# Eight-core attention and state-space layer: another order of VectorE's work inside attention, and the output projection's first weight tiles moved into the attention stage

## The edit

Six edits. In attention:

1. The diagonals stand behind chunk 1 and no longer behind chunk 0.
2. Parts 1 and 2 of a group stand one step later, behind chunk 3 and the late sums (`PARTS = 3`); the reciprocal keeps its place (`DIVIDED = 7`). For the last group they stand at the end.
3. `at_ps_max` is gone: the chunks go to the two `ou_ps_ssd` tensors of the output stage, which now exist from attention on.
4. ScalarE splits off the high part of six state-space tiles in steps 6 and 7 (`HIGH_AT`), and VectorE their low part: two at the end of step 6, two in step 7 ahead of its last `sum_pairs`, two in step 8 (`LOW_AT`). `HI_AT` gives the high parts places that attention no longer uses then.
5. TensorE multiplies the first four state-space tiles in step 8 (`ssd_rows`): two ahead of the last `fold_group`, two behind it, 24 matmuls each.

In the output stage:

6. Only the other 10 tiles are split there, the low parts all by VectorE, POOL does nothing. The four remaining state-space tiles go tile by tile for both n, the attention tiles for n = 0 tile by tile, for n = 1 as before.

```diff
-    LATE_SUMS, PAIR_SUMS, OUTPUTS = (3, 3), (5, 9), (7, 9, 9)
+    LATE_SUMS, PAIR_SUMS, DIVIDED, PARTS = (3, 3), (5, 9), 7, 3
+    HIGH_AT = ((6, 5), (6, 7), (7, 5), (7, 7), (7, 13), (7, 15))
+    LOW_AT = ((6, 9), (6, 9), (7, 8), (7, 8), (8, 4), (8, 4))
...
-        ps_max = ctx.enter_context(nc.psum_tensor("at_ps_max", [P, 2 * 1024], F32))
...
-                    to = (c % 2) * 1024 + odd * 512
-                    last = pe.matmul(ps_max[:, to:to + width], heads,
+                    to = odd * 512
+                    last = pe.matmul(ps_ssd[c % 2][:, to:to + width], heads,
...
+            def ssd_rows(x):
+                if x == 0:
+                    pe.wait_ge(chunk_top, N_CH * GROUPS_ALL)
+                pe.wait_ge(low_by_dve, x + 1)
+                for n in range(OWN_TILES):
+                    for c in range(2):
+                        out_products(pe, ys[:, n], w_hi, w_lo[:, x], c, KD + x, ps_ssd[n], KD, 2 * KD - 1)
...
                     if st.fold and u == fold_at(st):
+                        if not st.scores:
+                            for x in range(JOINED_FIRST):
+                                ssd_rows(x)
                         fold_group(st)
+                        if not st.scores:
+                            for x in range(JOINED_FIRST, JOINED):
+                                ssd_rows(x)
...
+                    if (st.m, u) in HIGH_AT:
+                        x = HIGH_AT.index((st.m, u))
+                        act.wait_ge(w_landed[w_early[x]], 16)
+                        out_high(act, keep, w_hi, w_raw[:, x], w_early[x], hi_done_w)
...
-                    if st.shift and c == 0:
+                    if st.shift and c == 1:
                         shift_diagonals(st)
...
-                    for part, at in enumerate(OUTPUTS):
-                        if st.fold and c == at:
-                            split_output(st, part)
+                    if st.later(2) and st.m <= GROUPS_ALL and c == PARTS:
+                        for part in (1, 2):
+                            split_output(st.m - 2, part)
+                    if st.fold and c == DIVIDED:
+                        split_output(st.m - 1, 0)
+                    for x, at in enumerate(LOW_AT):
+                        if (st.m, c) == at:
+                            dve.wait_ge(hi_done_w, x + 1)
+                            out_low(dve, keep, w_hi, w_raw[:, x], w_lo[:, x], w_early[x], low_by_dve)
+                if st.fold and not st.scores:
+                    for part in (1, 2):
+                        split_output(st.m - 1, part)
...
-            for k in attn_tiles[1::2]:
-                pool.wait_ge(hi_done, order.index(k) + 1)
-                pool.tensor_tensor(w_lo[k], w_raw[k], w_hi[:, k].bitcast(F32), ALU.subtract).then_inc(
-                    low_by_pool, 1)
...
+            for k in ssd_tiles[JOINED:]:
+                wait_split(k)
+                for n in range(OWN_TILES):
...
-            for k in order:
+            for k in order[SPLIT_EARLY:]:
```

More of the change, by code:

```diff
@@ L2196, with out_high, out_low, out_products @@
 HI_SLOTS, LO_SLOTS, Q_SLOTS = 3, 2, 4
-def stage_attention(nc, sem, io, keep, dram, ya, w_raw, w_early, w_landed, k_hi, k_lo, k_landed, q_all, q_landed):
+SPLIT_EARLY, JOINED, JOINED_FIRST = 6, 4, 2
+HI_AT = {k: at for k, at in zip([*range(KD, 2 * KD), *range(KD)], [*range(3, 11), 0, 1, 2, *range(11, 16)])}
+def out_high(act, keep, w_hi, w_raw, k, hi_done):
+    if k < KD:
+        act.activation(w_hi[:, HI_AT[k]], w_raw, ACT.Copy).then_inc(hi_done, 1)
+    else:
+        row = ROW_SSDG + k - KD
+        act.activation(w_hi[:, HI_AT[k]], w_raw, ACT.Copy, scale=keep["cols"][:, row:row + 1]).then_inc(hi_done, 1)
+def out_low(dve, keep, w_hi, w_raw, w_lo, k, low_by_dve):
+    if k < KD:
+        dve.tensor_tensor(w_lo, w_raw, w_hi[:, HI_AT[k]].bitcast(F32), ALU.subtract).then_inc(low_by_dve, 1)
+    else:
+        row = ROW_SSDG + k - KD
+        dve.scalar_tensor_tensor(w_lo, w_raw, keep["cols"][:, row:row + 1], w_hi[:, HI_AT[k]].bitcast(F32),
+                                 ALU.mult, ALU.subtract).then_inc(low_by_dve, 1)
+def out_products(pe, y, w_hi, w_lo, c, k, bank, first, last):
+    cut = slice(c * 512, (c + 1) * 512)
+    for p, (a, w) in enumerate(((0, w_hi[:, HI_AT[k]]), (0, w_lo), (1, w_hi[:, HI_AT[k]]))):
+        done = pe.matmul(bank[:, cut], y[:, a, k % KD], w[:, cut], start=(k == first and p == 0),
+                         stop=(k == last and a == 1))
+    return done
+def stage_attention(nc, sem, io, keep, dram, ya, ys, w_raw, w_lo, w_hi, w_early, w_landed, hi_done_w, low_by_dve,
+                    ps_ssd, k_hi, k_lo, k_landed, q_all, q_landed):
     HEADS_Q = Q_PER_KV * P
@@ L2748, in wait_split @@
             def wait_split(k):
-                if k < KD and k % 2:
-                    pe.wait_ge(low_by_pool, k // 2 + 1)
-                else:
-                    pe.wait_ge(low_by_dve, k - KD + 1 if k >= KD else KD + k // 2 + 1)
-            def products(n, c, k, bank, first, last):
-                y = (ya if k < KD else ys)[:, n]
-                for p, (a, w) in enumerate(((0, w_hi[:, k]), (0, w_lo[k]), (1, w_hi[:, k]))):
-                    done = pe.matmul(bank[:, c * HALF:(c + 1) * HALF], y[:, a, k % KD],
-                                     w[:, c * HALF:(c + 1) * HALF], start=(k == first and p == 0),
-                                     stop=(k == last and a == 1))
-                return done
@@ L2765, in _ @@
-            for n in range(OWN_TILES):
-                for k in ssd_tiles:
-                    wait_split(k)
-                    for c in range(2):
-                        done = products(n, c, k, ps_ssd[n], KD, K2 - 1)
-                done.then_inc(ssd_done, 1)
-            for n in range(OWN_TILES):
-                for c in range(2):
-                    for k in attn_tiles:
-                        wait_split(k)
-                        done = products(n, c, k, ps_attn[n], 0, KD - 1)
-                    done.then_inc(attn_done, 1)
+                pe.wait_ge(low_by_dve, order.index(k) + 1)
@@ new lines, in _ @@
+            for k in ssd_tiles[JOINED:]:
+                wait_split(k)
+                for n in range(OWN_TILES):
+                    for c in range(2):
+                        done = out_products(pe, ys[:, n], w_hi, w_lo[k], c, k, ps_ssd[n], KD, K2 - 1)
+                    if k == K2 - 1:
+                        done.then_inc(ssd_done, 1)
+            for k in attn_tiles:
+                wait_split(k)
+                for c in range(2):
+                    done = out_products(pe, ya[:, 0], w_hi, w_lo[k], c, k, ps_attn[0], 0, KD - 1)
+                    if k == KD - 1:
+                        done.then_inc(attn_done, 1)
@@ L2778, in _ @@
+            for c in range(2):
+                for k in attn_tiles:
+                    done = out_products(pe, ya[:, 1], w_hi, w_lo[k], c, k, ps_attn[1], 0, KD - 1)
+                done.then_inc(attn_done, 1)
         @block.scalar
         def _(act):
-            for k in order:
+            for k in order[SPLIT_EARLY:]:
                 act.wait_ge(w_landed[k], 16)
-                if k < KD:
-                    act.activation(w_hi[:, k], w_raw[k], ACT.Copy).then_inc(hi_done, 1)
-                else:
-                    row = ROW_SSDG + k - KD
-                    act.activation(w_hi[:, k], w_raw[k], ACT.Copy, scale=keep["cols"][:, row:row + 1]).then_inc(
-                        hi_done, 1)
+                out_high(act, keep, w_hi, w_raw[k], k, hi_done)
@@ L2811, in _ @@
         def _(dve):
[L2812 removed]
+            for k in order[SPLIT_EARLY:]:
                 dve.wait_ge(hi_done, order.index(k) + 1)
[L2815 to L2824 removed]
+                out_low(dve, keep, w_hi, w_raw[k], w_lo[k], k, low_by_dve)
             dve.wait_ge(y_rms, 1)
@@ L2975, in build @@
         ya = sb("ya", [P, OWN_TILES, 2, WIDTH // P, P], F32R)
-        stage_attention(nc, sem, io, keep, dram, ya, w_raw, w_early, w_landed, k_hi, k_lo, k_landed, q_all, q_landed)
-        stage_out(nc, sem, io, keep, dram, out, ya, ys, (w_raw, w_lo), w_early, w_landed, w_hi)
+        ps_ssd = [ctx.enter_context(nc.psum_tensor(f"ou_ps_ssd{n}", [P, D_MODEL], F32)) for n in range(OWN_TILES)]
+        hi_done, low_by_dve = sem("ou_hi_done"), sem("ou_low_by_dve")
+        stage_attention(nc, sem, io, keep, dram, ya, ys, w_raw, w_lo, w_hi, w_early, w_landed, hi_done, low_by_dve,
+                        ps_ssd, k_hi, k_lo, k_landed, q_all, q_landed)
+        stage_out(nc, sem, io, keep, dram, out, ya, ys, (w_raw, w_lo), w_early, w_landed, w_hi, hi_done, low_by_dve,
+                  ps_ssd)
 def local_blocks(core):
```

27 lines of the change are left out of this document (6 added, 21 removed).

## The computation

```python
def gqa_dense(q, k, v):                      # 16 query heads, 4 key heads, 64 wide, 2304 keys
    s = jnp.einsum("bqkrd,bskd->bkrqs", qg, k) * ATTN_SCALE
    p = jax.nn.softmax(s, axis=-1).astype(v.dtype)
    return jnp.einsum("bkrqs,bskd->bqkrd", p, v)

def merge_heads(o_attn, g_attn, y_ssd, z, ssd_norm_g, w_out):
    y_a = o_attn * jax.nn.silu(g_attn)
    y_s = rms_norm(y_ssd * jax.nn.silu(z), ssd_norm_g)
    return jnp.concatenate([y_a, y_s], axis=-1) @ w_out
...
new_lat = x_lat + g_l * out_l                # then a final RMSNorm
```

## The kernel as it stood

| | us |
|---|---|
| three runs | 949.47, 949.69, 950.75 |
| median | 949.69 |
| the profiled execution's own time | 952.34 |
| its slowest core, first to last instruction (core 1) | 950.5 |
| its other cores | 932.2 to 945.6 |
| core 1: first exponent of attention, last one starts | 671.7, 880.4 |
| core 1: first matmul of the output stage | 896.36 |

### Its profile

One profiled execution on the slowest core, in us unless ns is written; L12 is line 12 of the kernel. 1 busy time (PEld: TensorE's weight loads), 2 busy tenths in 40 slices (PEclk: granted clock), 3 DMA queues, 4 the chain that ended last, 5 costly groups with the idle time before them and its releaser, 6 DMA issues. The chain is left out here.

```text
span 950.5 us, 12216 instructions; the slowest of 8 cores (932.2 to 950.5 us)
## 1 busy us (share of the span) xinstructions
PE 841.7 (89%) x4585; PEld 631.4 (66%) x4585; DVE 661.2 (70%) x814; ACT 389.8 (41%) x698; POOL 426.8 (45%) x290
## 2 busy tenths in 40 slices
PE   4876898989999999999998879985999999999596
PEld 1375888978888787888788769772443443344385
DVE  1365999854578668866697698767667666776773
ACT  2392775424333133331333444531334433455431
POOL 0407785101255254435457645413246544578350
PEclk9987899999999999999999989975687888999798
DMA  8955123632313332233314795675136314000201
GB/s 268 307 158 177 51 62 95 172 117 71 66 37 64 78 73 58 48 78 73 83 36 112 214 259 135 152 162 151 40 114 138 105 66 132 12 12 7 89 1 44
DMA packets 110373, 97.88 MB, mean 103 GB/s; under 512 B 8649, under 2 KB 95721, under 8 KB 109291
## 3 DMA queue, kind: packets, MB, share of 16 engines
q1 hardware_dynamic: 103220, 91.21, 35.9%
q10 hardware_dynamic: 7095, 5.90, 1.9%
HBM read 82.11 MB, written 14.98 MB: 102 GB/s over the span
## 5 line engine op out<-in xcount | busy, mean ns | idle before, releaser
L1839 DVE SCALAR_TENSOR_TENSOR cm_y<-cm_cells,cols,cm_y 128x1036 f32<-128x1036 f32 (+1 forms) x80 | 147.6, 1845 | 2.8
L2558 ACT ACTIVATE at_prob<-at_ps_s 128x512 f32<-128x512 f32 x144 | 80.7, 596 | 121.9 <-PE at_ps_s L2449 121.1
L2602 DVE TENSOR_REDUCE at_top<-at_ps_max 128x2 f32<-128x1024 f32 (+1 forms) x80 | 85.5, 1113 | 58.7 <-PE at_ps_max L2469 58.1
L2405 POOL TENSOR_TENSOR at_sum_pool<-at_sum_pool,at_prob 128x1024 f32<-128x1024 f32 x32 | 77.4, 2419 | 76.6 <-ACT at_prob L2558 75.3
L824 PE MATMUL acc<-h_hi,cm_w_hi 128*128 128x512 f32 (+2 forms) x280 | 103.7, 370 | 3.1 <-POOL cm_w_lo L1745 3.1
L826 PE MATMUL acc<-h_hi,cm_w_lo 128*128 128x512 f32 (+2 forms) x280 | 101.5, 362 | 0.0
L825 PE MATMUL acc<-h_lo,cm_w_hi 128*128 128x512 f32 (+2 forms) x280 | 101.4, 362 | 0.0
L2496 PE MATMUL at_ps_o<-at_prob,at_v 128*64 128x512 f32 x288 | 86.9, 687 | 0.0
L1958 DVE TENSOR_TENSOR cm_xw<-cm_turn,far_cols 128x512 f32<-128x512 f32 (+1 forms) x48 | 25.2, 551 | 65.3 <-PE cm_turn L1211 48.9
L2449 PE MATMUL at_ps_s<-at_q,at_k_hi 128*128 128x512 f32 x144 | 70.1, 486 | 0.0
L2449 PEld LDWEIGHTS at_ps_s<-at_q,at_k_hi 128*128 128x128 f32 x144 | 30.1, 209 | 59.6 <-ACT at_prob L2558 37.3
(11 more groups left out here) (298 smaller groups left out, 2299.3 us busy)
## 6 DMA issues: line engine op xcount, KB each, us to landing
first_w<-in_w_in_dram SPq DMA_DIRECT2D x18, 512.0 KB, 6.5
staging<-in_ada_w_dram SPq DMA_DIRECT2D x4, 2048.0 KB, 24.6
x_low<-in_x_t_dram SPq DMA_DIRECT2D x4, 2048.0 KB, 20.0
ou_early_raw<-in_w_out_dram SPq DMA_DIRECT2D x16, 512.0 KB, 7.6
ow_w_raw<-in_w_in_dram SPq DMA_DIRECT2D x10, 512.0 KB, 6.6
at_k_hi<-k_t SPq DMA_DIRECT2D x8, 576.0 KB, 10.6
fr_ada_gate<-in_ada_w_dram SPq DMA_DIRECT2D x8, 512.0 KB, 4.4
cm_w_raw<-cs_rows SPq DMA_DIRECT2D x16, 256.0 KB, 8.5
```

The costliest lines, as they stand in the source:

```text
L1839: dve.scalar_tensor_tensor(out, src[:, k:k + width], tap, out, ALU.mult, ALU.add).then_inc(done, 1)
L2405: pool.tensor_tensor(sum_pool[:], left, pair_of(st.m, q).rearrange("p t c -> p (t c)"), ALU.add).then_inc(pool_added, 1)
L2558: act.activation(pair_of(st.m, u // 2)[:, u % 2], ps_s[:, (u % 2) * HEADS_Q:(u % 2 + 1) * HEADS_Q], ACT.Exp).then_inc(exp_done, 1)
L2602: dve.tensor_reduce(top[:, r:r + 2, x:x + 1], pair, AX.X, ALU.max).then_inc(chunk_top, 1)
```

## A guess before measuring

TensorE was taken to bound attention where it doesn't wait, core 1 being slowest by its clock. Its terms, 15.4 - 1.0 - 2.1 + 11.5 = 23.8 us, took the median from 949.69 to 925.9, say 926 us; range 916 to 935.

## On the chip

The kernel now needs 3.3% less time.

The changed kernel takes **919.15 us** (median of four runs, 914.56 to 921.88) against 950.22 for the kernel before beside it: ratio 0.967, 95% interval 0.962 to 0.972. On another chip, later, it took 915.72 against 947.48, ratio 0.968, interval 0.964 to 0.972. Single executions of several kernels, of the kernel before too, had four or more cores at the low clock for most of their time (up to 1013.8 us); the ratios leave them out.

The account below looks back on a forecast made before the run.

Parts of the forecast that it names:

- step 7: Attention's step 7: two low parts ahead of the late sums make the fold late, 2.1 us lost.
- the end: From attention's last values to the output's attention half: state-space matmuls fill TensorE's waits, 11.5 us gained, bounds 9.5 to 13.5.
- Steps 2 to 5: Attention: the stall ahead of chunk 3 goes at each start, 17.8 us gained on core 4, 15.4 on core 1.
- Step -1: Start of attention: with the diagonals behind chunk 1, up to one chunk's time is lost, taken as 1.0 us.
- the race: Step 7: late sums against POOL's next instruction; if VectorE wins the first, nothing is lost instead of 2.1 us.
- The alternation: Step 7: VectorE and POOL take turns by whole instructions, late sums meet two more adds, ending near 868.5, fold 2.1 us late.
- The slowest core: Whole kernel: core 1, at the low clock until 779 us, stays slowest and gains 23.8 us, giving 926 us.
- the case I gave for that: Whole kernel, no core held at the low clock: core 4's kind sets the time, 918 us; 915 to 921 had 0.10.
- (a): Attention steps: another wait replaces the stall, half the stalls' gain stays, 934 us; chance 0.12 together with (b).
- (b): End of attention doesn't shorten as the chain of sums stretches, 6 us less gain, 932 us; chance 0.12 with (a).
- (d): Steps 2 to 5: the stalls stay because chunk 3 waits for something else, 941 us; chance 0.04.
- (c): Attention without standstills spreads the 0.81 clock to other cores from 619 us on, 958 us median; chance 0.04, 0.03 ending slower.

Follow-up runs that it names:

- join only: The changed kernel with both of VectorE's order edits in attention undone, w_out's split and the joined state-space rows kept; 945.53 us, ratio 0.990.

## Afterwards

### Why the prediction held, and where it failed

On cores at full clock, core 4 before and core 0 after, the stretch went from 291.6 to 261.0, -30.6; my terms for such a core add up to -26.2. The difference, 4.4, is about step 7 (2.1), the end (1.6), and steps 0 and 6, which I had at nothing.

- **Steps 2 to 5**: predicted -17.8, measured 112.1 to 94.4, -17.7. The slack of 1.2 us for chunk 3 was as worked out, that of the fold 1.1 for 1.6, as the diagonals took 2.59 us behind POOL's add where I allowed 1.97. Right for the two edits together. That the first of them does nothing there I did not see: I took the diagonals' 1.97 as their price, when 1.3 of it came from the parts ahead of them.
- **Step -1**: +1.0 predicted, +1.1 measured. Step 0 is 0.5 shorter again on core 0, and from the spread of step 5 to that of step 6 it takes 20.99 us for 21.34; I had neither.
- **Step 7, the step that failed**: "the fold is 2.1 us late" was 0. The late sums won the race, which I had named as the case where nothing is lost and had not taken. The alternation itself held up to POOL's fold of the sums; there VectorE stood waiting for that fold with the first late sum, and POOL's add was released by ScalarE 0.07 us too late to go ahead (844.04 and 844.11 on core 5). I had given VectorE's sums two adds to wait for; they wait for one. The margin is thin, but it is 0.06 to 0.07 us on all sixteen cores of the two traced executions. The 2 us do exist where CAST and low part still stand in front, in both kernels that keep them.
- **The end, sized too small**: -11.5 predicted, -13.1 measured (38.1 to 25.0). The fold came 6.6 us behind the values, not 7.2, and the last reciprocal 9.4, not 11; TensorE was in the next block 13.8 us behind the values for 14.95 (there my sum has a slip: 897.4 and 0.3 make 897.7, not 897.9). The 0.3 us that I counted back for the attention half's new order did not come: from its first matmul to the end it takes 29.6 us before and after. My range, 9.5 to 13.5, held the whole.
- **The slowest core**: my sum was made for a core at the low clock until 779 us, as core 1 of the kernel before was. No core was in the profiled execution; the case I gave for that, 918, with a chance of 0.10 for 915 to 921, came true and not the forecast. That 918 is so near to 919.15 is luck in part: with better terms it would have been 914, and two of the later runs of this kernel took 912.10 and 914.12. In the traced run of 916.81 us its slowest core was at 0.81 for 54.7 us, in pieces and nearly all ahead of attention; at 27.09 for 23.58 us of work that is some 7 us by my estimate, which hid the 4.4 us of gain that I had too little.
- **Rivals**: (a) and (b) fell, since all waits at a step's start went and the end shortened; (d) too. (c), the 0.81 level, did not come as a rule with the missing standstills. Inside the stretch, both traced kernels with stalls of 2.3 us (before, join only) have it for 96 to 101 us on one pair of cores, 0 and 1; of the nine traced executions without a stall in the steps one has it for long, the changed kernel's second, for 104 to 107 us on two pairs. In the first it came on all four pairs, but in pieces of at most 15.1 us and nearly all ahead of attention. It isn't shown that the change leaves its frequency alone; for that the runs are too few. The Trainium skill's rule (TensorE: Matmul & The Clock Gate, part 1), a limit on the whole die once three cores run dense matmuls, doesn't fit the windows above: core 2 has 24.00 busy us of 24.00 at 1.00 beside cores 0 and 1 at 0.81.
